# The last two units of every second pass run product by product instead of unit by unit

## The edit

The last round already ran its last two units together (`last_two_units`); now every round's second pass does. The function takes S2 and S1 of the last but one unit, waits for the weights of the last unit, takes S2 and S1 of that, then S3 of both, and then A22 of both, tile by tile. The last but one unit's `unit_done` comes with its A22 on the second tile, three matmuls ahead of the end of the pass. In the down rounds with late activations both units' `down_lo` is waited for ahead of the pair.

```diff
-            for n in range(NU - 2):
+            for n in range(NU):
                 r, g, j = UNITS[n]
                 b = (r - R_DOWN) // 2
+                if g == 1 and j == ROUND_K[r] - 1:
+                    continue
                 pe.wait_ge(f_lo_done, n + 1)
...
                 if r >= R_DOWN and (r - R_DOWN) % 2 == 0:
                     pe.wait_ge(down_lo, SPLIT_NTH[b, g, j] + 1)
+                    if g == 1 and j == ROUND_K[r] - 2:
+                        pe.wait_ge(down_lo, SPLIT_NTH[b, g, j + 1] + 1)
...
+                elif j == ROUND_K[r] - 2:
+                    last_two_units(n)
                 else:
...
-            last_two_units(NU - 2)
```

## The program it belongs to

```python
def swiglu(h, w_gu, w_down):
    gu = jnp.einsum('bsd,df->bsf', h, w_gu)
    gate, up = gu[..., :D_FF], gu[..., D_FF:]
    return jnp.einsum('bsf,fd->bsd', jax.nn.silu(gate) * up, w_down)

    # in the layer
    h = rmsnorm(x, ffn_norm_g[i])
    x = x + swiglu(h, ffn_w_gate_up[i], ffn_w_down[i])
```

## Baseline

| what | value |
|---|---|
| median of three runs | 2122.91 us (2120.49 to 2123.09) |
| profiled execution | 2122.04 us, span 2120.3 us |
| granted clock of TensorE | 0.998 |
| PE matmul busy | 2108.6 us, 99% |
| DVE busy | 1523.9 us, 72% |
| ACT busy | 943.0 us, 44% |
| chain that ended last | PE 96%, DVE 2%, DMA 1% |

### Profiler output for the unedited kernel

The page is one execution under the profiler, slowest core; times in us unless marked ns, Lnnn a source line. Parts: engine busy times, 40 slices in busy tenths (PEclk is TensorE's granted clock), DMA queues, the critical chain, the costliest instruction groups (busy, mean ns, idle before and its releaser), DMA issues.

```text
span 2120.3 us, 28272 instructions
## 1 busy us (share of the span) xinstructions
PE 2108.6 (99%) x10401; PEld 1845.1 (87%) x10401; DVE 1523.9 (72%) x2106; ACT 943.0 (44%) x1280; POOL 194.0 (9%) x356
## 2 busy tenths in 40 slices
PE   9999999999999999999999999999999999999998
PEld 8999999999998888888888888888888888888887
DVE  4565566565455435888888888888888977969978
ACT  6333333333344335454444444444444564554533
POOL 0332332233221000000000000000000000000000
PEclk9999999999999999999999999999999999999999
DMA  6465656665234334665766666666667887868866
GB/s 187 118 190 185 212 184 190 200 196 180 79 117 146 115 117 143 203 214 184 236 207 203 221 218 195 220 211 211 206 224 231 287 270 243 269 218 269 268 191 211
DMA packets 269052, 422.45 MB, mean 199 GB/s; under 512 B 17010, under 2 KB 116372, under 8 KB 265636
## 3 DMA queue, kind: packets, MB, share of 16 engines
q1 hardware_dynamic: 247904, 353.98, 53.1%
q10 hardware_dynamic: 21060, 67.27, 8.9%
HBM read 369.52 MB, written 51.68 MB: 199 GB/s over the span
## 4 chain that ended last, share of the span: by engine, by line
PE 96%; DVE 2%; DMA 1%; SPq 0%; issue 0%; DVEq 0%; ACT 0%; ACTq 0%
PE gemm L592 11%; PE gemm L594 11%; PE gemm L593 11%; PE gemm L798 11%; PE gemm L799 11%; PE gemm L800 11%; PE aux L798 8%; PE aux L799 8%; PE aux L800 8%; PE aux L593 1%; PE aux L594 1%; PE aux L592 1%; PE aux L849 1%; PE aux L646 1%; DMA f_raw<-in_ffn_w_gate_up 1%; DVE f_lo L1500 1%
## 5 line engine op out<-in xcount | busy, mean ns | idle before, releaser
L1500 DVE TENSOR_TENSOR f_lo<-f_raw,f_hi 128x1536 fp32r<-128x1536 f32 (+1 forms) x229 | 452.4, 1980 | 71.5 <-ACT f_hi L1150 40.3
L592 PE MATMUL gemm<-w_hi,act_t 128*128 128x384 f32 (+2 forms) x1280 | 451.1, 352 | 1.1 <-issue 0.7
L594 PE MATMUL gemm<-w_hi,act_t 128*128 128x384 f32 (+2 forms) x1280 | 444.1, 347 | 0.0
L593 PE MATMUL gemm<-w_lo,act_t 128*128 128x384 f32 (+2 forms) x1280 | 443.8, 347 | 0.0
L798 PE MATMUL gemm<-f_hi,a_form 128*128 128x512 f32 x1056 | 411.1, 389 | 0.0
L800 PE MATMUL gemm<-f_hi,a_form 128*128 128x512 f32 x1056 | 411.1, 389 | 0.0
L799 PE MATMUL gemm<-f_lo,a_form 128*128 128x512 f32 x1056 | 410.8, 389 | 0.0
L798 PE MATMUL aux<-f_hi,a_form 128*128 128x512 f32 x792 | 311.5, 393 | 1.3 <-DVE f_lo L1558 0.7
L800 PE MATMUL aux<-f_hi,a_form 128*128 128x512 f32 x792 | 308.4, 389 | 0.0
L799 PE MATMUL aux<-f_lo,a_form 128*128 128x512 f32 x792 | 308.3, 389 | 0.0
L1106 ACT ACTIVATE f_hi<-f_raw 128x1536 fp32r<-128x1536 f32 x132 | 196.2, 1486 | 215.9 <-DMA f_raw<-in_ffn_w_gate_up 80.5
(11 more groups left out here) (190 smaller groups left out, 2254.4 us busy)
## 6 DMA issues: line engine op xcount, KB each, us to landing
f_raw<-in_ffn_w_gate_up SPq DMA_DIRECT2D x264, 512.0 KB, 4.2
w_raw<-in_fox_w_in SPq DMA_DIRECT2D x189, 256.0 KB, 3.5
f_raw<-in_ffn_w_down SPq DMA_DIRECT2D x88, 512.0 KB, 4.7
f_raw<-in_ffn_w_gate_up SPq DMA_DIRECT2D x88, 256.0 KB, 4.0
f_raw<-t_scratch SPq DMA_DIRECT2D x44, 512.0 KB, 4.8
w_raw<-in_fox_w_out SPq DMA_DIRECT2D x16, 1024.0 KB, 5.1
pre_w<-in_ffn_w_down ACTq DMA_DIRECT2D x22, 512.0 KB, 5.2
pre_rows<-in_ffn_w_down ACTq DMA_DIRECT2D x22, 512.0 KB, 7.1
```

Of the source, the lines that this page charges most:

```text
L592: mm(out, a_hi, b_hi, start=first, stop=False)
L593: mm(out, a_hi, b_lo, start=False, stop=False)
L594: return mm(out, a_lo, b_hi, start=False, stop=last)
L1500: v.tensor_tensor(f_lo[:, n % 4, 0:3 + g], f_raw[:, n % 4, 0:3 + g], f32(f_hi[:, n % 3, 0:3 + g]), ALU.subtract).then_inc(f_lo_done, 1)
```

## A guess before measuring

The prediction took TensorE to bound the feed-forward with no gap, so the change could only add waits: 14.6 + 4.4 + 2 = 21 us, giving 2144 us, range 2135 to 2156.

## Timing with the edit

Change in run time: +1.7%.

The changed kernel takes 2157.84 us (median; 2153.82 to 2159.17) beside 2122.45 us for the kernel before in the same runs: 35.4 us more, a ratio of 1.0167 with a 95% interval of 1.0155 to 1.0179. The profiled execution has a span of 2157.4 us, the one of before 2120.3 us. The granted clock is 0.998 in both, so none of it is the clock.

A forecast was written before the change was run, and what follows sets the result against it.

The forecast's parts named there:

- The direction: Whole kernel: the change can only add waits on TensorE; slower given a chance of 0.92.
- the three places: Last unit's low weights 14.6 us; ACT's bank read after the first two down rounds 4.4; late load in 16 rounds 2.
- The first term: Last unit's low weights, needed after 12 matmuls instead of 24: 12.6 us in 11 gate and up rounds, 14.6 with two down rounds.
- The 1.0 us read for the second down round: Second down round's pair: low weights needed at 1837.35, subtractions end at 1838.34, so TensorE waits 1.0 us.
- The fourth, taken alike: Fourth down round's pair: the same 1.0 us wait for low weights assumed as in the second down round.
- The second term: End of the first two down rounds: ACT's bank read stands behind the weight copy; 2.2 us, twice, 4.4 us.
- the 0.7 us in the forecast: ACT's read of the bank the next pass opens with: estimated 0.7 us for 512 columns until the bank is free.
- The third term: Load freed by the late signal: weights ready near 7.3 us after the pass's end, needed at 8.2; 2 us for 16 rounds.

## Looking back

### Why the prediction was wrong in size

**The direction and the three places held, two of the three sizes did not.** It was forecast that TensorE, which ran the feed-forward nearly without a gap, could only gain waits, at three places, and that the kernel would take 2144 us, with 2135 to 2156 as the range. It took 2157.84: +35.4 us instead of +21. Two terms of the sum fell short by some 7 us each, the first and the third.

**The main cause** of the measured outcome is the early need. The last unit's low weights are wanted after 12 matmuls of the last two units and not after 24, 2.7 us sooner, and DVE doesn't have them by then: 19.9 us of gaps in 13 rounds, 21.5 with what TensorE loses as it takes up its pace again. With the wait put six matmuls later and nothing else touched, the kernel took 2141.21 us, 16.6 us less. With the need early, but the last but one unit's signal that its buffers are free (`unit_done`) given 2.5 us ahead of the pass's end and not 0.5, it still took 2147.96 us, 25.4 more than before. The rest is that late signal: given late in the old order of matmuls, it alone cost 12.9 us. The two, 21.5 and 12.9, come to 34.4 of the 35.4 us.

**The first term, 14.6 us, was mis-sized; it measured 19.9 us in gaps and 21.5 with the slow restarts.** The step that failed reads "TensorE waits 1.15 us in each of the 11 gate and up rounds: 12.6 us". That wait was read from one round, the first, and the distance between DVE's work and TensorE's isn't the same in all. In the kernel before, the first round's subtraction of the last unit ends 1.14 us behind the moment at which 12 matmuls of the last two units are done. In the fifth round (the last two units' first matmul, then that subtraction and the next; one takes 2.29 us):

```profile
1210.87 0.50 PE L798 MATMUL aux<-f_hi,a_form 128*128 128x512 f32 x1
...
1213.28 3.96 DVE L1500 TENSOR_TENSOR f_lo<-f_raw,f_hi 128x2048 fp32r<-128x2048 f32 x2 [1.12 <-ACT f_hi L1150]
```

Twelve matmuls behind 1210.87 is 1213.59, and the subtraction ends at 1215.57, 1.97 us behind. Over the eleven gate and up rounds it is 0.90 to 1.97 us and 16.1 in sum, against 16.4 measured, so the figures for it stood in the trace. They foretell the sum and not each round: the eighth had 0.90 us in the kernel before and waited 1.59 in the changed one. In the changed kernel the eleven gaps run from 0.88 to 1.85 us; what moves DVE's work against TensorE's from round to round stays open. The 1.0 us read for the second down round measured 1.81. The fourth, taken alike, measured 1.72, and its subtraction was 1.65 us behind already in the kernel before. The restart, 0.12 us after each wait, was missing altogether.

**The second term, 4.4 us for ACT's read of the bank behind the weight copy, was right: 3.9 us of gaps at the ends of the first two down rounds.** In the changed kernel the weight copy on ACT starts with the late signal and the read behind it, which TensorE waits for (timeline, end of the second down round):

```profile
1871.17 1.49 ACT L1110 ACTIVATE f_hi<-f_raw 128x1536 fp32r<-128x1536 f32 x1 [7.14 <-PE gemm L800]
...
1872.56 1.06 ACT L1201 ACTIVATE rows<-aux 128x512 f32<-128x512 f32 x2
```

The next pass's first matmul starts at 1873.28, 0.72 us behind the read's start; the 0.7 us in the forecast had been an estimate with no row beside it. But it isn't a cost that can be taken off by itself: with that read put ahead of the copy the kernel took 2156.18 us, 1.7 less than the changed kernel and within the spread of the runs, as waits for weights took its place.

**The third term, 2 us for the late load in 16 rounds, measured some 9 us.** The step that failed reads "the weights are ready near 7.3 us after the pass's end and are needed at 8.2. It mostly holds" (its own terms, -0.5 + 4.2 + 1.5 + 1.8, give 7.0). The late signal alone, in the old order, cost 12.9 us; less the 3.9 for the banks (3.5 us of gaps in that run, and restarts) some 9 us are waits for weights that come late and for work that stands behind them on DVE. Over the eleven gate and up rounds that run lost only 1.6 us. There the step held: behind the sixth of them the weights were ready 7.4 us after the pass's end in the changed kernel. It was false from the last of them on, where the next weights are those of the down projection, because the 4.2 us from issue to landing is a figure of the gate and up loads. In the changed kernel the third unit's weights are copied 4.4 to 4.8 us after their load was issued behind the first ten rounds, and 5.9 to 6.3 us behind the last six. Behind the sixth gate and up round, and behind the third down round:

```profile
1309.65 0.38 SPq L431 DMA_DIRECT2D f_raw<-in_ffn_w_gate_up  x1
...
1314.28 1.49 ACT L1110 ACTIVATE f_hi<-f_raw 128x1536 fp32r<-128x1536 f32 x1 [1.91 <-DMA f_raw<-in_ffn_w_gate_up]
...
1942.13 0.38 SPq L431 DMA_DIRECT2D f_raw<-in_ffn_w_down  x1
...
1948.21 1.49 ACT L1110 ACTIVATE f_hi<-f_raw 128x1536 fp32r<-128x1536 f32 x1 [4.57 <-DMA f_raw<-in_ffn_w_down]
...
1951.54 0.50 PE L798 MATMUL aux<-f_hi,a_form 128*128 128x512 f32 x1 [0.60 <-DVE f_lo L1504]
```

In the second case the weights are ready 8.9 us after the pass's end (1942.62), and TensorE waits. In both cases the DMA engines had been all but idle before and no other load stands in front, so neither makes the difference. The next unit's weights are issued right behind in both, and in the second case another load (`x_piece`) 1.9 us behind; why a load of down weights takes longer stays open.

The longest of these waits, 1.95 us, stands at the fourth unit behind the second down round, where loads of stored activation forms go through the same queue. The load of the next pass's third unit now starts half a microsecond ahead of the pass's end. Stretches of the kernel before and then of the changed kernel, each ending near the second down round's end or in the microseconds behind it (us, busy us of PE, PEld, DVE, ACT and POOL with counts, granted clock, DMA share, GB/s):

```profile
1838.00:1845.40 7.40, 7.40 (x35) 6.11 (x34) 5.77 (x7) 4.03 (x5) 0.00 (x0) 1.00 0.84 231
1845.40:1852.00 6.60, 6.60 (x31) 5.47 (x30) 6.60 (x9) 2.81 (x4) 0.00 (x0) 1.00 0.98 373
```

```profile
1866.00:1873.30 7.30, 5.83 (x27) 4.54 (x25) 1.04 (x2) 2.13 (x3) 0.00 (x0) 1.00 0.12 34
1873.30:1880.00 6.70, 6.53 (x28) 5.06 (x29) 6.70 (x10) 3.52 (x5) 0.00 (x0) 1.00 0.94 313
1880.00:1888.00 8.00, 6.25 (x28) 4.86 (x26) 6.34 (x6) 3.29 (x4) 0.00 (x0) 1.00 0.99 360
```

The share of the DMA engines around the end of the pass falls from 0.84 to 0.12, and their work begins later. First the kernel before (the third unit's load, the fourth unit's, and ACT's copy of the fourth unit's weights), then the changed kernel with the form loads between and with TensorE's wait:

```profile
1840.14 0.38 SPq L431 DMA_DIRECT2D f_raw<-in_ffn_w_down  x1
...
1845.58 0.38 SPq L431 DMA_DIRECT2D f_raw<-in_ffn_w_down  x1
...
1853.36 1.49 ACT L1106 ACTIVATE f_hi<-f_raw 128x1536 fp32r<-128x1536 f32 x1 [5.07 <-DMA f_raw<-in_ffn_w_down]
```

```profile
1871.16 0.38 SPq L431 DMA_DIRECT2D f_raw<-in_ffn_w_down  x1
...
1872.10 1.85 SPq L414 DMA_DIRECT2D a_raw<-forms_scratch  x3
1873.99 0.98 SPq L431 DMA_DIRECT2D f_raw<-in_ffn_w_down  x1
...
1884.71 1.49 ACT L1110 ACTIVATE f_hi<-f_raw 128x1536 fp32r<-128x1536 f32 x1 [5.41 <-DMA f_raw<-in_ffn_w_down]
...
1888.05 0.50 PE L798 MATMUL aux<-f_hi,a_form 128*128 128x512 f32 x1 [1.79 <-DVE f_lo L1504]
```

The fourth unit's weights took 10.7 us from issue to copy, and 7.8 already in the kernel before. From the third unit's issue to the fourth unit's copy it is 13.2 us in the kernel before and 13.5 in the changed one, and 13.5 too with the late signal alone and with the signal 2.5 us ahead: the whole batch of two weight loads and three form loads moves with the signal. The Trainium skill ("DMA: Bandwidth & Descriptors", Queues, rings and completion order) says that each DMA engine takes the descriptors of one issuing queue in ring order. The trace agrees as far as it goes: the weights issued right behind three form loads of the same queue took 10.7 us, those with no form load ahead of them 6.1. That they would have landed in time without the form loads was not tried.

The fourth unit's weights were ready 11.3 us after the pass's end in the kernel before, where TensorE wanted them at 12.2, and are ready at 16.3 in the changed kernel. With the signal 2.5 us ahead they were ready at 14.3, and the gap was still 1.92 us, because the bank gaps of 2.0 us, which had put off TensorE's own need by as much, had gone.

**A wait that was not forecast** is one of 0.9 us in the first down round, where the low activations of both units are now wanted at the start of the last but one.

**What the change was to bring** did come: in the first round DVE's first read of the second pass's banks starts 6.8 us ahead of the next pass, where it was 4.5. But nothing was waiting for these reads, so it is worth nothing here. TensorE waited for no such read in the kernel before, so there was no wait to take away.

### What to carry to other kernels

When an order of work brings forward the moment at which an input is needed, measure in every round how long that input is ready ahead, and sum; one round is a sample of a distance that here varied by a microsecond. Grouping two units product by product also delays the signal that frees the first unit's buffers, so look at what hangs on that signal: the loads that wait for it, and on an engine that works in order, all that stands behind the wait. Read the time from issue to landing from the loads in question, at the place in question: here it was 4.2 us by the median of the gate and up loads, 6.1 for a load of down weights behind a pass, and 10.7 for one behind three form loads.

### What the runs showed of the hardware

After a wait TensorE doesn't take up its pace at once: the first matmul behind a wait is shown 0.47 to 0.50 us long instead of 0.39, the next starts after 0.30 to 0.34 us instead of 0.227, and about 0.12 us are lost with each wait beyond the wait itself. Two waits in a row cost less than their sum would say: taking away 3.9 us of gaps at the banks brought 1.75 us of gaps elsewhere. Loads of the same size took different times at the same place in the program: 4.4 to 4.8 us from the issue of one unit's gate and up weights to their copy, 5.9 to 6.3 us for down weights.
